# A streaming-encoder layer on eight cores: x of the first tiles in eight buffers, weight blocks in 512-column pieces, scans and key transposes moved

### Which function is being tuned?

```
mod = silu(c) @ w_ada + b_ada ; shift, scale, gate = split(mod, 3)
h = rmsnorm(x, g_norm) * (1 + scale) + shift
z = h @ w_in        # pv, pg, q, k, v, gg, a_low, mg_pool, mg_gla
y_pool = grouped_mix(pool(pv)) * pool_scale * silu(pg)      # trailing means of 2, 4, 8, 16 tokens
log_a = log_sigmoid(a_low @ w_alpha_up + b_alpha) / 16
o = gated linear attention of q, k, v with cumulated log_a  # state carried from chunk to chunk
y_gla = rmsnorm(o, g_gla_head) * silu(gg)
merged = sigmoid(mg_pool) * (y_pool @ w_pool_out) + sigmoid(mg_gla) * (y_gla @ w_gla_out)
y = rmsnorm(x + gate * (merged @ w_out), g_final)
```

### What does the change do?

1. The first eight groups of x (tiles 0 and 1) get a buffer each: `x_in` is the two `xt` and six more over the region that later holds the pooling's buffers. Their eight loads stand ahead of everything on SP. Those of tile 0 wait for nothing; those of tile 1 wait until scl0, scl1, shf0 and shf1 have landed, no longer for pg1. The writers of that region (`pv` on ACT and POOL) wait until all eight groups are scaled.
2. `XA` of tile 1 moves from ahead of the pg columns of tile 0 to behind the fourth to seventh of them.
3. The f32 blocks lie in HBM as 8 pieces of 128 x 512, so a load reads runs of 2 KB (512 columns) and writes runs of 1 KB, where it read runs of 16 KB and wrote 8 KB.
4. `us` is a new step for DVE's scan, taken out of `up`. At the ends of tiles 2 to 6 it stands behind `wo` 2 of four, and `ux` behind `wo` 3. In the pair it stands behind the last FM (tile 0), behind `v` 2 (tile 1) and behind `wo` 3 of tile 0 (tile 2). FM 1 stands behind pg(1,6), FM 2 behind pg(1,7), and the first `ux` behind pv(0,6).
5. `kTp` moves behind `v` 0 and `S1` 0 behind `v` 1; in the pair `kTp` of tile 0 stands behind v(1,0) and al(1), and `S1` 0 in the middle of tile 1's k columns.
6. `wo` waits before each matmul of its contraction only for the `wgo` column that it reads, not for all eight.

```diff
-    out = [("pg", 0, j) for j in POOL]
-    out += [("al", 0, 0)] + [("XP", 1, s) for s in range(NSUB)] + [("XF", 1, 0), ("FM", 0, 0), ("FM", 0, 1), ("up", 0, 0)]
-    out += [("pg", 1, 6), ("pg", 1, 7), ("FM", 0, 2), ("pg", 1, 4), ("FM", 0, 3), ("pg", 1, 5), ("ux", 0, 0)]
-    out += [("pv", 0, 6), ("pv", 0, 7), ("pg", 1, 2), ("pg", 1, 3), ("pv", 0, 4), ("pv", 0, 5), ("pg", 1, 0), ("pg", 1, 1)]
+    out = []
+    for m, j in enumerate(POOL):
+        out.append(("pg", 0, j))
+        if 3 <= m < 7:
+            out.append(("XA", 1, m - 3))
+    out += [("al", 0, 0)] + [("XP", 1, s) for s in range(NSUB)] + [("XF", 1, 0), ("FM", 0, 0), ("up", 0, 0)]
+    out += [("pg", 1, 6), ("FM", 0, 1), ("pg", 1, 7), ("FM", 0, 2), ("pg", 1, 4), ("FM", 0, 3), ("us", 0, 0), ("pg", 1, 5)]
+    out += [("pv", 0, 6), ("ux", 0, 0), ("pv", 0, 7), ("pg", 1, 2), ("pg", 1, 3), ("pv", 0, 4), ("pv", 0, 5), ("pg", 1, 0), ("pg", 1, 1)]
...
-    out += [("k", ti, 2), ("k", ti, 3), ("kTp", ti, 0), ("kTp", ti, 1)]
+    out += [("k", ti, 2), ("k", ti, 3)]
...
-    out += [("v", ti, 0), ("S1", ti, 0)]
+    out += [("v", ti, 0), ("kTp", ti, 0), ("kTp", ti, 1)]
...
-    out += [("v", ti, 1), ("v", ti, 2)]
+    out += [("v", ti, 1), ("S1", ti, 0), ("v", ti, 2)]
...
+        out += [("al", ti + 1, 0), ("wo", ti, 0), ("up", ti + 1, 0), ("wo", ti, 1), ("wo", ti, 2), ("us", ti + 1, 0), ("wo", ti, 3), ("ux", ti + 1, 0)]
...
-    out = [("setup", 0, 0), ("XL", 0, 0), ("XL", 0, 1)]
-    for n in range(8):
-        out.append(("XA", n // 4, n % 4))
-        if n < 6:
-            out.append(("XL", (n + 2) // 4, (n + 2) % 4))
...
+    out = [("setup", 0, 0)] + [("XL", ti, s) for ti in range(2) for s in range(NSUB)]
+    for s in range(NSUB):
+        out += [("XA", 0, s), ("XP", 0, s)]
+    out += [("ada", 0, j) for j in range(4)] + [("mod", 0, 0), ("XF", 0, 0)]
...
-    din("w_blk", [len(NAMES), 128, 4096])
+    din("w_blk", [len(NAMES), 8, 128, 512])
...
+        x_in = xt + [A.view(offP + 4096 * i, [128, D], F32) for i in range(6)]
...
                 for cb in range(2):
                     for k in range(8):
+                        if ready:
+                            w.wait_ge(S["e_" + ready], done(ready, ti, k))
...
-                    w.wait_ge(S["e_wgo"], done("wgo", ti, 7))
-                    rows("wo", ti, i, "wo", mrg[o])
+                    rows("wo", ti, i, "wo", mrg[o], "wgo")
...
-                    eng.dma_start(out=home[key].rearrange("p k n -> p (k n)"), in_=dr["w_blk"][NAMES.index(name)]).then_inc(S[landed[name][0]], 16)
+                    eng.dma_start(out=home[key], in_=dr["w_blk"][NAMES.index(name)].rearrange("k p n -> p k n")).then_inc(S[landed[name][0]], 16)
...
-                    w.wait_ge(S["x_hn"], n - 1)
-                    if ti == 1:
-
-                        w.wait_ge(S[landed["pg1"][0]], landed["pg1"][1])
-                    eng.dma_start(out=xt[n % 2], in_=dr["x"][r0:r0 + 128, :]).then_inc(S["d_x%d" % (n % 2)], 16)
+                    if n >= 8:
+                        w.wait_ge(S["x_hn"], n - 1)
+                    elif ti == 1:
+
+                        for name in ("scl0", "scl1", "shf0", "shf1"):
+                            w.wait_ge(S[landed[name][0]], landed[name][1])
+                    dst, there, _ = x_of(n)
+                    eng.dma_start(out=dst, in_=dr["x"][r0:r0 + 128, :]).then_inc(there, 16)
```

More of the change, by code:

```diff
@@ L133, in pair_steps @@
     out += [("q", 0, h) for h in range(4)] + [("k", 0, h) for h in range(4)]
[L134 to L137, removed]
+    out += [("v", 1, 0), ("al", 1, 0), ("kTp", 0, 0), ("kTp", 0, 1), ("v", 1, 1), ("up", 1, 0), ("v", 1, 2), ("us", 1, 0), ("v", 1, 3), ("ux", 1, 0)]
+    out += [("q", 1, h) for h in range(4)] + [("k", 1, 0), ("k", 1, 1), ("S1", 0, 0), ("k", 1, 2), ("k", 1, 3)]
     fill = [("gg", ti, j) for ti in range(2) for j in range(8)]
@@ L244, in tile_steps @@
     if nxt:
[L245 to L249, removed]
+        out += [("al", ti + 1, 0), ("wo", ti, 0), ("up", ti + 1, 0), ("wo", ti, 1), ("wo", ti, 2), ("us", ti + 1, 0), ("wo", ti, 3), ("ux", ti + 1, 0)]
+    else:
+        out += [("wo", ti, s) for s in range(NSUB)]
     return out
 def steps(NT):
[L255 to L263 removed]
+    out = [("setup", 0, 0)] + [("XL", ti, s) for ti in range(2) for s in range(NSUB)]
+    for s in range(NSUB):
+        out += [("XA", 0, s), ("XP", 0, s)]
+    out += [("ada", 0, j) for j in range(4)] + [("mod", 0, 0), ("XF", 0, 0)]
     out += pair_steps()
@@ L456, in build_nc @@
         names = ["m_" + k for k in KIND] + ["e_" + k for k in KIND]
-        names += ["d_cols", "d_wup", "d_wal", "d_wpg", "d_gfin", "d_x0", "d_x1"]
+        names += ["d_cols", "d_wup", "d_wal", "d_wpg", "d_gfin", "d_x0", "d_x1"] + ["d_xs%d" % n for n in range(8)]
         names += ["d_xr%d" % s for s in range(4)] + ["d_y%d" % s for s in range(4)] + ["d_yp%d" % s for s in range(4)]
@@ L525, in columns, with rows @@
                 r.then_inc(S["m_" + kind], 1)
-            def rows(kind, ti, s, blk, lhs):
+            def rows(kind, ti, s, blk, lhs, ready=None):
                 sl = [block_in(blk + "0", ti), block_in(blk + "1", ti)]
@@ L675, in scalar @@
                 elif step == "XA":
-                    w.wait_ge(S["d_x%d" % (n % 2)], 16 * (n // 2 + 1))
+                    src, there, val = x_of(n)
+                    w.wait_ge(there, val)
                     w.wait_ge(S["x_mean"], n - 1)
@@ L820, in vector @@
                         r.then_inc(S["x_hT"], 1)
-                elif step == "up":
+                elif step == "us":
                     w.wait_ge(S["g_ln"], ti + 1)
@@ L878, in vector @@
                     w.wait_ge(S["m_oTp"], n - 1)
+                    w.wait_ge(S["e_k"], done("k", max(1, ti), 3))
                     rs = stat[:, 8 + 4 * (i % 2):12 + 4 * (i % 2)]
```

18 lines of the change are left out of this document (13 added, 5 removed).

### Where does the old version spend its time?

How to read it: one execution, slowest core, us unless ns; L and a number is a source line. 1 busy time by engine, 2 the same in 40 slices (tenths; PEclk the granted TensorE clock), 3 DMA queues, 4 the chain that set the end, 5 groups by cost and what they waited for, 6 DMA issues and landing times.

```text
span 1355.1 us, 19402 instructions; the slowest of 8 cores (1349.1 to 1355.1 us)
## 1 busy us (share of the span) xinstructions
PE 1246.0 (92%) x6628; PEld 602.0 (44%) x6628; DVE 665.6 (49%) x893; ACT 531.0 (39%) x1011; POOL 150.2 (11%) x295
## 2 busy tenths in 40 slices
PE   0449999999989999899998999999999999999996
PEld 0224444554434455344543455444554455444542
DVE  1126843344847434483444734475345834475334
ACT  1135245434244253334524364343534264343421
POOL 1201101111113010011100111001100111011101
PEclk9969999999989999999999999999999999999998
DMA  9999615777745664265643555354643565334621
GB/s 170 156 213 212 165 50 140 186 141 156 249 142 168 185 224 153 82 226 190 218 152 118 184 200 203 109 191 170 246 148 147 174 207 211 125 128 168 226 102 62
DMA packets 38431, 226.77 MB, mean 167 GB/s; under 512 B 4528, under 2 KB 4544, under 8 KB 17088
## 3 DMA queue, kind: packets, MB, share of 16 engines
q1 hardware_dynamic: 34272, 197.70, 41.9%
q0 software_dynamic: 4064, 27.84, 13.2%
HBM read 215.61 MB, written 37.75 MB: 187 GB/s over the span
## 4 chain that ended last, share of the span: by engine, by line
PE 82%; DVE 7%; DMA 5%; issue 3%; ACT 2%; POOL 0%; DVEq 0%; POOLq 0%; SPq 0%; ACTq 0%
PE ps L524 59%; PE ps L534 15%; DMA arena<-x 4%; DVE arena L904 1%; PE ps L570 1%; PE ps L643 1%; PE ps L629 1%; PE ps L630 1%; PE ps L636 1%; PE ps L562 1%; DVE arena L946 1%; DVE arena L825 1%; DMA arena<-w_blk 1%; DVE arena L909 1%; DVE arena L953 1%
## 5 line engine op out<-in xcount | busy, mean ns | idle before, releaser
L524 PE MATMUL ps<-arena 128*128 128x512 bf16 x4096 | 900.1, 380 | 34.7 <-ACT arena L766 24.3
L524 PEld LDWEIGHTS ps<-arena 128*128 128x128 bf16 x4096 | 398.6, 98 | 507.8 <-issue 43.1
L534 PE MATMUL ps<-arena 128*128 128x512 bf16 x1024 | 234.6, 388 | 19.5 <-DVE arena L953 13.8
L534 PEld LDWEIGHTS ps<-arena 128*128 128x128 bf16 x1024 | 100.1, 100 | 147.4 <-issue 38.3
L904 DVE TENSOR_TENSOR arena<-arena 128x1024 f32<-128x1024 f32 (+3 forms) x80 | 98.9, 1236 | 50.1 <-ACT arena L760 36.6
L800 DVE TENSOR_SCALAR arena<-arena 128x1024 bf16<-128x1024 f32 x32 | 24.1, 753 | 153.0 <-POOL arena L996 153.0
L873 DVE SCALAR_TENSOR_TENSOR arena<-arena,ps 128x256 f32<-128x256 f32 x128 | 53.0, 476 | 61.0 <-PE ps L636 60.9
L931 DVE TENSOR_TENSOR arena<-ps,arena 128x512 bf16<-128x512 f32 x64 | 44.1, 689 | 65.6 <-PE ps L524 65.6
L746 ACT ACTIVATE arena<-ps 128x256 bf16<-128x256 f32 x128 | 47.3, 384 | 59.4 <-PE ps L630 59.4
L772 ACT ACTIVATE arena<-ps 128x512 bf16<-128x512 f32 x64 | 38.1, 597 | 75.3 <-PE ps L524 75.1
L953 DVE TENSOR_TENSOR arena<-ps,arena 128x1024 f32<-128x1024 f32 x32 | 38.2, 1216 | 52.6 <-PE ps L534 52.5
(11 more groups left out here) (93 smaller groups left out, 950.7 us busy)
## 6 DMA issues: line engine op xcount, KB each, us to landing
arena<-wscr SPq DMA_DIRECT2D x120, 1024.0 KB, 6.1
arena<-x SPq DMA_DIRECT2D x64, 512.0 KB, 7.1
arena<-w_blk POOLq DMA_DIRECT2D x26, 1024.0 KB, 16.2
wscr<-arena SPq DMA_DIRECT2D x20, 1024.0 KB, 11.2
y<-arena SPq DMA_DIRECT2D x32, 512.0 KB, 7.2
arena<-w_pool_group POOLq DMA_DIRECT2D x1, 512.0 KB, 22.9
arena<-g_final SPq DMA_DIRECT2D x1, 512.0 KB, 45.0
arena<-w_al POOLq DMA_DIRECT2D x1, 32.0 KB, 18.8
```

The source lines that it names most:

```text
L524: r = eng.matmul(pb, lhsT=sl[:, k, c0:c0 + 128], rhs=rhs[:, k, :], start=(k == 0), stop=(k == 7))
L534: r = eng.matmul(pp[:, cb * 512:(cb + 1) * 512], lhsT=lhs[:, k, s * 128:(s + 1) * 128], rhs=sl[cb][:, k, :], start=(k == 0), stop=(k == 7))
```

### What were the times without the change?

| what | us |
|---|---|
| median of 3 runs (1353.36 to 1356.07) | 1355.19 |
| the profiled execution's own time | 1356.65 |
| its span on its slowest core, core 5 | 1355.1 |
| spans of the eight cores | 1349.1 to 1355.1 |
| PE busy in the span | 1246.0 (92%) |
| DVE busy | 665.6 (49%) |
| ACT busy | 531.0 (39%) |
| POOL busy | 150.2 (11%) |

### What did the forecast say?

PE was taken as the bound, losing time at the DMA-bound start and at the tile ends and k columns. Start 21.5 plus tiles 27.5 made 49.0 us: 1356.65 - 49.0 = 1307.6 us, range 1299 to 1325.

### Faster or slower?

The kernel now needs 2.8% less time.

The changed kernel takes 1317.72 us (median of 4 runs, 1316.03 to 1319.43); the kernel before took 1355.63 us beside it. The ratio is 0.9722, with a 95% interval of 0.9703 to 0.9741: faster by 38 us. The point forecast was 1307.6, so 10 us of the expected gain did not come; the time lies inside the range of 1299 to 1325, but outside the 1301 to 1313 that had the chance of 0.64. The profiled execution took 1316.03 us, its slowest core is core 3 with a span of 1314.5 us, and all eight cores lie between 1311.4 and 1314.5.

The account below looks back on a forecast made before the run.

Parts of the forecast that it names:

- The two places: PE's idle spells: the start, with a 22.87 us gap, and the tile ends with the k columns, where short waits recur.
- pvT1 is late next: Start: with the gap closed, FM waits for block pvT1, landing at 74.8; FM at 75.0, a shift of 18.9 us.
- I take zero, the nearer row: Block loads: smaller pieces cost nothing per byte, since 4 KB rows cost no more than 8 KB rows; 30% kept in range.
- the ledger: Start: bytes ahead of pvT1 at 0.31 MB/us; 2.3 MB more cost 7.4 us, less 3 us for the queue running dry.
- rival 4: Start: gap closes, but late v0, v1 or q keeps the pooling chain from starting earlier; 30 us gained, 1326.5; chance 0.07.
- The two waits behind the pooling chain: Start, behind PE's wait for DVE at 175.03: waits of 1.05 (transposes) and 1.54 (S2) go, worth 2.6 us.
- The tiles: Tile ends and k columns: waits at wo, kTp and v go, with lost clock; 16.3, 6.4, 3.2 and 1.6, together 27.5 us.
- The margin of 2 us at ACT: Tile ends: ACT's first eviction is due near 733.6, its bank wanted at 735.5, so the later scan costs nothing.
- Rival 1: Block loads: the pieces cost 30% more, so the start loses 14 us: 1321.6; chance 0.13.
- rival 2: Block loads: pieces hold blocks to half rate, pvT1 47 us later, 75 us lost on PE: 1383, slower; chance 0.05.
- rival 3: POOL's issues: eight times as many pieces make each dearer; at 8 us, tile 1's factors come 24 us late: 1332; chance 0.03.
- Rival 5: Tile ends: ACT's later exponentials hold back evictions, the wait moves to the next tile's columns, 16 us halved: 1316; chance 0.08.

Follow-up runs that it names:

- e3: The kernel before with only the changed tile ends, `us`, the places of `kTp` and `S1`, and the finer `wo` wait; start and blocks as before: 1325.27 us.
- f3: The changed kernel with blocks in 16 KB runs again and the squares of tile 1 ahead of the pg columns again: 1311.24 us.
- e4: The changed kernel, small pieces kept, with the keep-writes of pg1 and pg0, and g_final, held until pvT0 has landed: 1307.73 us.
- g1: The changed kernel with blocks in 16 KB runs again and the keep-writes of pg1 and pg0, and g_final, held until pvT0 has landed: 1302.52 us.
- f2: The changed kernel with blocks in 16 KB runs again and the exponentials of tile 0 behind ACT's eviction of pv(0,7): 1299.56 us.

### Why was the prediction right, and where its size was off?

- **What bounds the kernel: right.** The two places were where the time lay, and e3 shows that they add up.
- **The squares ahead of the evictions: right.** f3 brings a gap of 9.65 us back by that edit alone.
- **pvT1 is late next: right, but at 83.8 instead of 74.8**, so FM began at 84.17, not at 73 to 77. This is the step that was mis-sized. "I take zero, the nearer row" for the pieces: at one order of the queues they cost 6.8 us (e4 against g1). The row that I took as nearest compares rows of 4 and 8 KB, and a cost that sits on each piece would show four times as large at 1 KB as at 4 KB. And the ledger's keep-writes: I counted 1.8 MB of them, 5.8 us at 0.31 MB/us, and forgot g_final (0.5 MB), which stands behind them on SP and landed in 14.3 us. Measured are 8.5. The rest of the ledger was too dear: without pieces and keep-writes it gives 70.4 + 1.6 - 3 = 69.0, where g1 has 66.7. So it is 66.7 + 6.8 + 8.5 = 82.0 in the mean of the cores instead of 69.0 + 0 + 5.8 = 74.8. I had named larger turns for x, and in rival 4 for the keep-writes, but asked there only whether they hold back v0, v1 or q, not pvT1.
- **The Trainium skill on the pieces** (DMA: Bandwidth & Descriptors, Why small descriptors are slow (HBM only)): its three cycles for each packet gave an estimate of 9% on the blocks' 47 us, 4 us. The rows agree in the sign and show more, 6.8 us, which is 14% of the same 47. The time that I worked out from it, 1311.6, was 6 us low: the turns were not in it either.
- **From FM to the pooling chain: nearly right,** 28.9 where 27.5 was taken. The chain began at 113.06, not at 100 to 103, because FM was late. But "the exponentials still follow" was a cost that I saw and left: f2 shows 6 us in it.
- **The two waits behind the pooling chain: half right.** The waits went (2.6 us), but PE now arrives 3.35 us ahead of DVE at the q columns, and the 16 matmuls behind that wait took 1.55 us longer. The start: 9.4 of the measured 9.8 where 21.5 was forecast.
- **The tiles: right, 31.0 for 27.5.** Measured from the wait behind `wo` 0 of one tile to that of the next, the time between fell by 9.29, 6.46, 7.03, 1.74 and 1.74 us for tiles 2 to 6 (for tile 2 from 555.62 - 386.07 = 169.55 to 536.54 - 376.28 = 160.26); the forecast's terms by the same cut are 9.1, 6.4, 6.7, 1.4 and 1.4. For tile 7, up to the end of its `wo`, it fell by 4.77 where 2.55 was forecast: the 64 last matmuls took 15.66 behind the wait of 2.16 and would take 14.0 at the rate of after (12.46 / 57 each). From 1331.5 to 1333.5 the granted clock there was 0.50, a loss that I had counted for the other tiles and not for this one.
- **The margin of 2 us at ACT held.** No wait of PE for an L774 eviction stands behind an end of a tile; the one at 95.87 (1.90 us) is in the start.
- **Rivals.** Rival 1 is nearest in its mechanism, at half of its price (6.8 us for 14); half rate (rival 2) is excluded, and so is rival 3: the issues cost 0.88 to 0.93 us, where I had read no price of the count, but nothing waited for them. Rival 4 would leave the pooling chain at 121; it came at 113. Rival 5's wait did not come.

That the time still lies in the range is in part luck: the tiles gave 3.5 us more than forecast, while the start gave 11.7 less.

The sum: 21.5 + 27.5 = 49.0 was forecast against the profiled execution; 1356.65 - 1316.03 = 40.6 came. The forecast was worked out against the profiled execution, and the median of the changed kernel lies 1.7 above its own: 49.0 - 40.6 + 1.7 = 10.1, the distance from 1307.6 to 1317.72.

### What carries over to other kernels?

An edit can change its sign with its neighbours: the pieces gained 8 us while x was what PE waited for, and cost 14 us once x had buffers of its own, so try each part of a change with and without the others. Where the DMA engines are full, write down every transfer of every queue ahead of the one that is waited for, and ask of a new piece size not only what it costs by the byte, but which queue gets the larger turns by it. A write that nobody waits for can stand behind the loads that somebody does, or be left beside pieces large enough that it creeps. And before the start of a step is read as the landing of its block, look whether the step waited for that block: in g1 it did not.
